# Two-layer MoE trunk on one core: the second-product matrices of the expert loop are issued from ScalarE's queue instead of SyncE's

### Which function is being tuned?

```
# hierarchical_moe, cut: 32 experts, each token goes to 2 of them
def expert_block(args):
    xe, e = args
    return (jax.nn.silu(xe @ w1[e]) * (xe @ w3[e])) @ w2[e]
# w1, w3: (32, 1024, 512) float32, 2 MB each per expert; w2: (32, 512, 1024), 2 MB per expert
```

### What was edited?

The loads of w2 in the loop are taken out of SP's order and put into ACT's. ACT reads the expert's number itself and starts the two transfers from its own queue, directly behind the instructions of `take_y`, which wait for the same `y_done` that SP waited for. No byte, buffer or matmul is added or left out. To let the first loads differ, ACT's iterations 1 and 2 are written out ahead of its loop.

```diff
-                def down(b, i, readers=0):
-                    e = expert(b, i)
-                    sp.wait_ge(s["y_done"], (i - readers) * 2 + (pairs * 2 + (b + L + 1)))
-                    if readers:
-                        sp.sem_inc(w2_in[b], 32)
-                    down_weights(L, b, e)
...
                 up(0, 2, readers=1)
                 up(1, 1)
-                down(0, 2, readers=1)
-                down(1, 1)
                 up(1, 2)
                 with sp.Fori(3, trips) as i:
                     up(0, i)
-                    down(1, i - 1)
                     up(1, i)
-                    down(0, i)
-                down(1, trips - 1)
...
+                def load_second(b, i):
+
+                    e = act.value_load(bei[0:1, bass.ds(i * 2 + b, 1)], min_val=0, max_val=NX - 1)
+                    w2 = a["moe_w2"][L][bass.ds(e, 1)][0].rearrange("(p k) n -> p k n", p=P)
+                    for f in (slice(0, 2), slice(2, 4)):
+                        act.dma_start(W4[EXPERT[b] + 2][:, f, :], w2[:, f, :]).then_inc(w2_in[b], 16)
+
-                def pair_of_blocks(i, first=False):
+                def pair_of_blocks(i, first=False, load=None):
+                    if load is not None:
+                        load_second(0, load)
                     take_hidden(0, i)
                     if not first:
                         take_y(1, i - 1)
+                        load_second(1, i)
                     gate_hidden(0, i)
...
                 pair_of_blocks(0, first=True)
-                with act.Fori(1, trips) as i:
-                    pair_of_blocks(i)
+                act.sem_inc(w2_in[0], 32)
+                pair_of_blocks(1, load=2)
+                pair_of_blocks(2)
+                with act.Fori(3, trips) as i:
+                    pair_of_blocks(i, load=i)
```

### What did one profiled run look like?

One profiled execution on the slowest core, in us unless ns is written; L12 is line 12 of the kernel. 1 busy time (PEld: TensorE's weight loads), 2 busy tenths in 40 slices (PEclk: granted clock), 3 DMA queues, 4 the chain that ended last, 5 costly groups with the idle time before them and its releaser, 6 DMA issues.

```text
span 1823.9 us, 23747 instructions
## 1 busy us (share of the span) xinstructions
PE 1749.8 (96%) x9202; PEld 839.4 (46%) x9202; DVE 536.0 (29%) x982; ACT 525.6 (29%) x941; POOL 168.2 (9%) x208
## 2 busy tenths in 40 slices
PE   8999999999999999989998999999999999989898
PEld 4555777465533343333334433786443333333333
DVE  2154555422422231313133004312242232222123
ACT  3245332523322222122223004423332222222223
POOL 2000351110100000000002000221100000000000
PEclk9999999999999999999999999999999999999999
DMA  7210100363499999999983113106299999999995
GB/s 197 92 47 1 48 2 2 116 234 138 169 401 406 421 421 421 422 421 421 421 364 128 47 64 120 47 0 234 100 353 398 413 421 421 421 421 421 421 422 212
DMA packets 98357, 466.42 MB, mean 256 GB/s; under 512 B 23407, under 2 KB 25567, under 8 KB 49146
## 3 DMA queue, kind: packets, MB, share of 16 engines
q1 hardware_dynamic: 87392, 450.98, 61.6%
q10 hardware_dynamic: 6298, 6.68, 1.2%
q0 software_dynamic: 4608, 7.92, 1.2%
HBM read 468.12 MB, written 6.29 MB: 260 GB/s over the span
## 4 chain that ended last, share of the span: by engine, by line
PE 71%; DMA 23%; DVE 2%; ACT 2%; issue 1%; SPq 0%; POOL 0%; DVEq 0%; ACTq 0%; POOLq 0%
PE ps L1130 64%; DMA W<-in_moe_w 23%; PE ps L1339 2%; PE ps L1863 1%; PE ps L1826 1%; ACT MK L899 0%; POOL sqo L633 0%; PE ps L1574 0%; PE ps L1276 0%; SPq L439 0%; PE ps L1143 0%; PE ps L1366 0%; PE ps L1778 0%; DVE gcs L2275 0%; DVE gsn L2306 0%
## 5 line engine op out<-in xcount | busy, mean ns | idle before, releaser
L1130 PE MATMUL ps<-W,xgT 128*64 128x512 f32 x1984 | 458.2, 599 | 12.2 <-DMA W<-in_moe_w 10.7
L1130 PE MATMUL ps<-HT,W 128*128 128x512 f32 (+2 forms) x896 | 337.7, 533 | 5.0 <-DVE XT L2433 2.2
L1130 PE MATMUL ps<-W,act 128*64 128x512 f32 x992 | 237.1, 611 | 28.0 <-DMA W<-in_moe_w 28.0
L1130 PEld LDWEIGHTS ps<-W,xgT 128*64 128x64 f32 x1984 | 131.2, 136 | 260.4 <-issue 239.7
L1130 PEld LDWEIGHTS ps<-HT,W 128*128 128x128 f32 (+1 forms) x896 | 166.3, 188 | 163.9 <-issue 148.9
L1086 ACT ACTIVATE ysb<-ps 32x512 f32<-32x512 f32 x248 | 146.0, 589 | 264.2 <-PE ps L1130 262.0
L2433 DVE TENSOR_TENSOR XT<-ps,XT 128x512 f32<-128x512 f32 x248 | 159.8, 686 | 171.0 <-PE ps L1130 171.0
L2427 DVE TENSOR_TENSOR act<-ps,sl 128x256 f32<-128x256 f32 x64 | 27.0, 422 | 471.0 <-ACT sl L1079 471.0
L1075 ACT ACTIVATE hs<-ps 128x512 f32<-128x512 f32 x64 | 38.2, 597 | 429.9 <-PE ps L1130 429.9
L1130 PE MATMUL ps<-spread,ysb 64*128 64x256 f32 x992 | 139.8, 401 | 2.7 <-DVE ysb L2453 1.7
L1130 PEld LDWEIGHTS ps<-W,act 128*64 128x64 f32 x992 | 65.5, 138 | 153.7 <-issue 111.1
(11 more groups left out here) (426 smaller groups left out, 1590.2 us busy)
## 6 DMA issues: line engine op xcount, KB each, us to landing
W<-in_moe_w SPq DMA_DIRECT2D x372, 1024.0 KB, 17.1
W<-in_od_w_in SPq DMA_DIRECT2D x6, 2048.0 KB, 8.9
W<-in_ev_w_in SPq DMA_DIRECT2D x3, 2048.0 KB, 7.8
W<-in_xa_wq SPq DMA_DIRECT2D x2, 2048.0 KB, 8.6
W<-in_xa_wo SPq DMA_DIRECT2D x2, 2048.0 KB, 12.0
WY<-in_moe_w SPq DMA_DIRECT2D x4, 1024.0 KB, 7.9
hrows<-hk ACTq DMA_DIRECT2D x8, 512.0 KB, 5.5
HT<-in_moe_w SPq DMA_DIRECT2D x4, 1024.0 KB, 7.7
```

The costliest lines, as they stand in the source:

```text
L1130: return te.matmul(o, l, r, start=first, stop=last)
```

### How long did it take before?

| | |
|---|---|
| median of 3 runs | 1827.1 us (1825.55 to 1827.49) |
| the profiled execution | 1825.77 us, span 1823.9 us |
| PE busy | 1749.8 us, 96% of the span |
| ACT busy, DVE busy | 525.6 us (29%), 536.0 us (29%) |
| transfers of expert matrices to W | 372 of 1 MB |
| the loops | about 516 to 945 us (layer 0) and 1361 to 1809 us (layer 1) |

### Did it help?

Change in run time: +0.99%.

| | before | after |
|---|---|---|
| median | 1826.32 us (1825.31 to 1827.49, 4 runs) | 1844.59 us (1840.76 to 1848.43, 4 runs) |
| profiled execution | 1825.77 us, span 1823.9 us | 1840.76 us, span 1839.0 us |

The ratio is 1.0099, with a 95% interval of 1.0086 to 1.0111: the change costs 18 us. Forecast were 1842.0, so 16.0 more than before.

What follows compares the result with a forecast made beforehand. PE was taken to bound the kernel early in each loop, bytes late. 1825.77 + 2 x (7.65 order of landing + 0.35 early dry spell) gave 1841.8 us, range 1823 to 1852.

Steps and rivals of the forecast that it cites:

- What bounds the loop: Each layer's loop: early PE at 28.06 us per iteration, late bytes at 31.09 us and 421 GB/s.
- What the change removes: SP loses two table reads and four issues per iteration, which delayed nothing: value 0.
- ACT's cost: ACT's added read and two issues per iteration, 1.75 us, fit under the copies' 2.39 us: value 0.
- The idle time in front of DVE's sums: In the profile after, new idle time there would show the prediction wrong; no size given.
- The early dry spell: Early in the loop, later w2 issue meets a nearly empty queue: 0.35 us per layer, between 0 and 1.5.
- The order of landing: Loop's end: w2 lands before the last `up(1)` second half, delaying PE 7.65 us per layer, bounds 4.1 and 9.0.
- The rule on queues: Transfers over several queues share the same engines, no bandwidth gained; by it alone the time stays as before.
- No change: Rival for the whole kernel: queues served nearly in issue order, or total bytes set the end; 1825.8 to 1829 us, chance 0.13.
- A higher rate: Rival: two queues fill the engines better; all 4% would give 8 us per layer, 1810 us; chance 0.06.
- PE's 28.06 us through the late loop: Rival: w2's own queue shortens the landing link; about eight late iterations per layer gain 3.03 us each, 1777 us; chance 0.03.
- Slower still: Rival: ACT's queue gets over half, transfers wait for copies, or ACT stalls; 1847, up to 1870 us; chance 0.11.
- The signs named ahead: Profile after: w2 lands about 10 us after issue, `up` matrices later, waits move from `down` into `up(1)`.

Runs made afterwards that it cites:

- both ends on SP: Against the changed kernel: w2 loads of each loop's first two and last three iterations back on SP, ACT issuing 21 of 29; 1827.47 us, ratio 0.9999.
- three iterations back: Against the changed kernel: w2 loads of each loop's last three iterations back on SP in the old order; 1831.95 us, ratio 1.0025.
- its doing alone: Against the kernel before: ACT issues only the last iteration's two w2 loads of each loop; 1843.05 us, ratio 1.0078.
- on one queue: Against the kernel before: SP issues everything, last iteration's w2 of b = 0 goes ahead of the second half of `up(1)`; 1838.61 us, ratio 1.0062.

### Why was the prediction right, step by step, and which steps missed?

**What bounds the loop: held, with a term missed.** Late iterations still take about 31.1 us, though PE's wait is now long in every second or third one instead of short in each. That alternation wasn't foreseen. "Inside the loop this only moves PE's stalls from `down` to `up`, as bytes set the pace" put the cost there at nothing; the late stretch of layer 1 had 417 GB/s where it had 421, so 1.5 us of transfers were moved later.

**What the change removes, nothing: held.** With both ends on SP and the middle on ACT the time is that of before (0.9999): no gain from SP's relief shows, and no cost of the middle is left over.

**ACT's cost, nothing: held.** The issue follows the wait and not the copies (0.78 us behind the first one), and the gate isn't delayed. I had put the issue at 1.0 us after `y_done`. The idle time in front of DVE's sums, named as a sign of being wrong, did grow (171.0 to 220.7 us), but all of it was ended by PE, and that in front of DVE's product fell from 471.0 to 436.1; together that is 14.8 us more, about what the kernel lost.

**The early dry spell, 0.35 us per layer: missed.** It failed at "what is issued up to then is done by then": I looked only at when w2 is issued and not at what its landing pushes back. Two executions wait at the head of layer 1's loop and lose 4.5 and 5.5 us of transfers behind it, above my bound of 1.5. The profiled execution of after has no such wait; its 35 GB/s x 20 us = 0.7 MB, or 1.7 us, are no more than what an execution with the old head showed (328 GB/s). On the mean the size of this term is not settled.

**The order of landing, 7.65 us per layer: mechanism shown, its size not separated, pattern right in one layer.** Shown by its undoing (1.0025 with three iterations back, 0.9999 with the head too), by its doing alone (1.0078) and on one queue (1.0062), where 4.1 us for one w2 in between came out as 4.2 and 3.4. The share of each queue was assumed equal. Where both had a backlog it was: from 1774.9 to 1778.9 the transfer engines spent 49.3% on SP's queue and 52.9% on ACT's. But from 1799.3 to 1803, while PE's last half was under way, it was 20.6% against 77.4%. The sum also took the engines as full up to 1803.5. In the kernel before they are not, behind the second half of the last `up(1)`:

```profile
1793.60:1798.60 5.00, 5.00 (x30) 2.14 (x30) 2.38 (x4) 0.00 (x0) 0.00 (x0) 1.00 0.59 247
```

So 7.65 is near the 7.8 us of layer 1 in part by luck. In those 7.8 are also the bytes that were not moved earlier, up to 1.7 us at the head and 1.5 in the late loop; no run tells how much of that reaches the last landing. "Layer 0 ends in the same pattern" was wrong in that execution. Its last long wait stood two iterations earlier; from there PE ran through to the end. The next two rows are from PE's order of time, after, layer 0:

```profile
895.21 3.68 PE L1131 MATMUL ps<-W,xgT 128*64 128x512 f32 x8 [4.01 <-DMA W<-in_moe_w]
...
954.22 1.94 PE L1131 MATMUL ps<-W,xgT 128*64 128x512 f32 x8
```

The last second half starts at 954.22 without a wait, 5.4 us later than before (948.77; both casts of `nit` stand at 499.5). Where the alternation stands when the loop ends decides between such cases. With only the last iteration moved, layer 1's last second half started 10.3 us late, 1.3 above my upper bound of 9.0. That bound left out the clock: 2.5 us stand in the slow groups between the two waits (3.68 + 1.85 us for 1.94 + 1.13).

**The clock behind the wait, not in the sum: missed.** Above: 1.6 us behind the last long wait of layer 1, so 7.8 + 1.6 = 9.4 there. With layer 0's 5.7 that is the 15.1 us by which the span grew. So the forecast of 16.0 is near partly by luck, because terms offset each other: the late landings, with all that is in them, are 5.4 + 7.8 = 13.2 us where I had 16.0, and the clock makes up much of the rest. The median of after lies 3.8 us above this execution; which term made the other runs longer is open.

**The rule on queues.** What the Trainium skill states ("DMA: Bandwidth & Descriptors", Rules for kernel authors), that spreading transfers over several engines' queues doesn't help bandwidth, agrees with the 421 GB/s of both kernels. Taken as "so nothing changes" it would have missed the 18 us: the interleaving is no gain in rate, and it undoes the order.

**The rivals.** No change: fell with 1.0099. A higher rate: 421 stayed. PE's 28.06 us through the late loop: it didn't come. Slower still: waits for the copies and a stalled ACT are not seen in the kernel after. ACT's queue did take more than its half for a while in the last iteration (77.4%), so this part of the rival holds there; what it cost beside equal shares is open.

**The signs named ahead.** `down` no longer waits for W, and the last wait is in the middle of the last `up(1)`, as forecast. The `up` matrices were forecast to be later; on the median they are earlier (10.8 and 20.0 us), and what is late is what PE needs last.

### What carries over to other kernels?

With full transfer engines, a second queue added no rate here but let what was issued last land ahead of what was needed first. Look for its price first not in the steady loop, where bytes set the pace, but at the loop's end, where nothing follows, and perhaps at its head, where lead is small: here the stream that kept the order of need through both ends cost nothing with the middle split. Compare a term read from one execution with executions in which its cause is absent: the 331 GB/s looked like a cost of the change until an unchanged head showed 328. When a wait is priced, read the granted clock behind it, and add what a slower one costs if PE is the bound there.

### What did the runs show of the hardware that was not expected?

Behind waits of 3.57 us (after), 4.22 us (same order on one queue) and 3.76 us (last iteration from ACT) PE's `up` matmuls of 1.94 us per eight took 2.50, 2.97 and 3.68 us. The granted clock over the stretches behind the first two reads 0.65 and 0.66, and over 1806.0 to 1809.5 of the third it reads 0.50. 3.68 us is nearly twice 1.94; that is the lower of the two levels, 1.2 GHz against 2.4, and the stretches of 0.65 hold some of each. Behind waits of 0.5 to 1.2 us (1795.05, 1808.93, 1815.50 above) eight matmuls took 1.94 us, at full clock. PE had been nearly without work for the 3 to 4 us before the clock was low (0.43 us busy of 4.00 at 1804).

The length of the wait alone doesn't decide. In the repeat of the kernel after, a wait of 3.19 us (up to 1562.27) was followed by 6 us at a granted clock of 1.00, and with half of w2 on each engine eight matmuls behind a wait of 1.76 us (1766.26) took 3.29 us. At the loop's end a slow stretch cost 1.6 us in two kernels and 2.5 in the third. In the middle, with both ends on SP, such stretches left nothing in the time (0.9999).
